# Tile 1's last gate branch, output projection and expert query placed between tile 0's expert rows

## The chip, the cores and the metric

The kernel runs on one core of a Trainium2 chip. The metric is the device time of one execution in microseconds (us); the kernel before took 2857.49 us, the median of 3 runs (2852.1 to 2860.66). A core has five engines with a queue each: TensorE (PE; its weight loads are shown as PEld), VectorE (DVE), ScalarE (ACT), GpSimd (POOL) and SyncE (SP), and 16 DMA engines that all transfers share.

## The reference, cut to what matters

One step of a decoder layer for 256 prompt rows and 8 sample rows, all in fp32. Three branches (a short convolution, attention over a memory, differential attention) each give Y_b; each is gated by its own sigmoid, and the sum goes through W_o. Then comes a feed-forward part with 16384 single-neuron experts: 8 heads choose 16 experts per row, so each row reads 128 rows of `peer_u` and 128 of `peer_v`, 2048 floats each.

```python
x = x + (g[:, :, 0] * y_conv + g[:, :, 1] * y_diff + g[:, :, 2] * y_mem) @ w_o
h = rms_norm(x, norm2_w)
q = (h @ w_peer_q).reshape(n, 8, 2, 128)
s1, s2 = q[:, :, 0] @ sub_keys[0].T, q[:, :, 1] @ sub_keys[1].T
# top 16 of s1, of s2, then the 16 best of the 256 sums: idx, gate = softmax
a = einsum('nhkd,nd->nhk', peer_u[idx], h)
x = x + einsum('nhk,nhkd->nd', gate * gelu(a), peer_v[idx])
```

## The kernel before, in words

The 264 rows are three tiles: tile 0 and tile 1 of the prompt (128 rows each) and the 8 sample rows. Activations lie transposed, 128 features on the partitions and 264 rows in the free dimension, and the weights are the stationary operand. All weights come in blocks of 256 columns through two slots of `wring` (2 MB a block, SP's queue, packets of 1 KB); the weights of the three branch outputs come through two slots of `bwring` (1 MB a block).

A **gate unit** (`gate_chunk`, 48 of them) is 16 products for 128 columns of the gate and 8 for the same columns of the branch's output; ACT takes the sigmoid, DVE multiplies and adds (the merge). The y products of a unit wait until the unit before is merged. Units 0 to 31 run with the attention between them; units 32 to 47, the differential branch, run alone in `branch(2, ...)`. Then `linear` runs W_o (16 **chunks** of 128 columns, 16 products each, `turner` transposing each result back to rows), the norm, and the expert query W_pq (16 chunks, `score` multiplying each by the sub keys). Two chunks of W_pq give the scores of one head.

From there the expert stage runs tile 0's 8 heads, then tile 1's 8 (16 groups of 16 expert picks), and the sample rows in between. DVE's `route` chooses the experts of a head. POOL gathers one row of `peer_u` for each of 128 partitions (`gather_u`, 1 MB) and one of `peer_v` (`gather_v`, 1 MB), in one order in which the V rows follow the U rows by `V_LEAD` = 28. DVE's `dot` multiplies a U row with h; TensorE's `add_rows` multiplies a V row by a diagonal matrix of weights (4 products of 512 columns) and sums in PSUM. A slot is free again when the dot (`u_used`) or the products (`v_used`) are done. There are 4 U slots (`UR`) and 8 V slots (`ER`), the latter in the memory of `wring`, `hT` and `oreg`, so the first V row waits for the last chunk of W_pq.

What sets the order is the order in which each engine's program is written out; between engines only semaphores order the work. The slots of `wring` are refilled when both chunks or units of a block are done (`chunk_full`, `y_full`).

## Time and profile before

| | |
|---|---|
| median of 3 runs | 2857.49 us |
| the profiled execution | 2857.79 us |
| its span, first to last instruction | 2855.9 us |
| busy: PE, PEld, DVE, ACT, POOL | 87%, 56%, 49%, 12%, 36% of the span |
| DMA | 913.67 MB, mean 320 GB/s |
| gathers' queue (q0), weights' queue (q1) | 63.0% and 20.3% of 16 engines' span |

The shares are means over a first half in which TensorE is nearly always busy and a second half in which the DMA engines are. What a change is worth is therefore read from the windows by stage, and the price of a transfer from the rows on the queues.

### The profile page before, as it was taken

What the parts mean: (1) busy time and instruction counts of PE and PEld (TensorE: products, weight loads), DVE (VectorE), ACT (ScalarE), POOL (GpSimd) and SP (SyncE); (2) the same over time, 40 slices, a digit from 0 to 9 for tenths busy, and PEclk for the clock granted to TensorE, in tenths of its full rate; (3) what the DMA queues carried; (4) which work ended last, traced back from release to release, by engine and by line L of the source; (5) the groups of instructions that cost most, each with busy time, mean ns of one, the idle gap of its engine ahead of it and who ended that gap; (6) DMA issues with size and microseconds to landing.
All of it is one profiled execution on the core that took longest, in us unless ns stands there. A gap on an engine that the chain in (4) does not pass through costs nothing.

```text
span 2855.9 us, 28287 instructions
## 1 busy us (share of the span) xinstructions
PE 2478.5 (87%) x9241; PEld 1592.3 (56%) x9241; DVE 1390.6 (49%) x2168; ACT 355.1 (12%) x760; POOL 1038.9 (36%) x952
## 2 busy tenths in 40 slices
PE   6899999979999999999998687777899587777777
PEld 4777788868766668888776333232333133223333
DVE  2365566862112213000057687876555655556543
ACT  2111000012221111000120211101011011111010
POOL 1165566020122210000015556556445443555442
PEclk9999999989999999999999899999899889999999
DMA  5499999594598975443459999999999989999999
GB/s 156 153 335 319 316 337 335 192 332 153 195 339 322 330 275 180 155 138 119 146 200 355 401 421 417 417 417 411 422 422 416 413 360 422 418 421 417 421 422 376
DMA packets 305393, 913.67 MB, mean 320 GB/s; under 512 B 15634, under 2 KB 195946, under 8 KB 236652
## 3 DMA queue, kind: packets, MB, share of 16 engines
q0 software_dynamic: 122304, 723.48, 63.0%
q1 hardware_dynamic: 182980, 188.92, 20.3%
q8 instruction: 47, 0.77, 0.1%
q14 instruction: 62, 0.51, 0.1%
HBM read 905.80 MB, written 6.56 MB: 319 GB/s over the span
## 4 chain that ended last, share of the span: by engine, by line
PE 53%; DMA 25%; DVE 12%; issue 5%; POOL 4%; ACT 1%; DVEq 0%; POOLq 0%; ACTq 0%; SPq 0%
PE ps L573 20%; PE ps L651 12%; DMA sb_S<-in_peer_u_dram,sb_ring 10%; DMA sb_bregion<-in_peer_u_dram,sb_ring 6%; PE ps L663 6%; PE ps L878 4%; DMA sb_mkv<-in_peer_u_dram,sb_ring 3%; PE ps L641 3%; PE ps L751 2%; DVE sb_bregion L1765 2%; DMA sb_wring<-in_w_in_dram 2%; DVE sb_S L1765 2%; DMA sb_S<-in_peer_v_dram,sb_ring 1%; POOL sb_bregion L486 1%; POOL sb_wring L486 1%
## 5 line engine op out<-in xcount | busy, mean ns | idle before, releaser
L878 PE MATMUL ps<-sb_wring,sb_ring 128*128 128x512 f32 x992 | 462.7, 617 | 129.7 <-DMA sb_wring<-in_peer_v_dram,sb_ring 80.8
L573 PE MATMUL ps<-sb_hT,sb_wring 128*128 128x264 f32 x2304 | 533.4, 393 | 18.2 <-DMA sb_wring<-in_w_peer_q_dram 8.7
L573 PEld LDWEIGHTS ps<-sb_hT,sb_wring 128*128 128x128 f32 x2304 | 442.2, 193 | 101.5 <-issue 23.1
L878 PEld LDWEIGHTS ps<-sb_wring,sb_ring 128*128 128x128 f32 x992 | 189.0, 197 | 404.2 <-issue 270.4
L1765 DVE CUSTOM_DVE_ANT_0 sb_bregion<-sb_bregion,sb_rows 128x2048 f32<-128x2048 f32 x128 | 293.6, 2294 | 228.7 <-DMA sb_bregion<-in_peer_u_dram,sb_ring 221.6
L651 PE MATMUL ps<-sb_hT,sb_wring 128*128 128x264 f32 x1536 | 365.8, 389 | 9.2 <-issue 6.8
L651 PEld LDWEIGHTS ps<-sb_hT,sb_wring 128*128 128x128 f32 x1536 | 286.5, 190 | 74.8 <-issue 27.7
L486 POOL DMA_INDIRECT sb_bregion<-in_peer_u_dram,sb_ring x132 | 187.2, 1419 | 280.2 <-DVEq L1183 228.0
L878 PE MATMUL ps<-sb_hT,sb_ring 128*128 128x512 f32 x496 | 234.9, 623 | 46.2 <-DMA sb_hT<-in_peer_v_dram,sb_ring 35.0
L878 PE MATMUL ps<-sb_oreg,sb_ring 128*128 128x512 f32 x496 | 223.4, 597 | 39.8 <-DMA sb_oreg<-in_peer_v_dram,sb_ring 37.2
L1150 ACT ACTIVATE sb_ring<-sb_ident,sb_ring 128x128 f32<-128x128 f32 x248 | 99.6, 402 | 909.5 <-PE ps L878 702.1
L1765 DVE CUSTOM_DVE_ANT_0 sb_S<-sb_S,sb_rows 128x2048 f32<-128x2048 f32 x64 | 146.7, 2292 | 107.1 <-DMA sb_S<-in_peer_u_dram,sb_ring 102.7
L1765 DVE CUSTOM_DVE_ANT_0 sb_mkv<-sb_mkv,sb_rows 128x2048 f32<-128x2048 f32 x64 | 146.7, 2292 | 105.2 <-DMA sb_mkv<-in_peer_u_dram,sb_ring 101.9
L878 PEld LDWEIGHTS ps<-sb_hT,sb_ring 128*128 128x128 f32 x496 | 95.4, 198 | 183.7 <-issue 134.7
L486 POOL DMA_INDIRECT sb_wring<-in_peer_v_dram,sb_ring x128 | 160.1, 1251 | 84.8 <-PE ps L878 43.6
L878 PEld LDWEIGHTS ps<-sb_oreg,sb_ring 128*128 128x128 f32 x496 | 91.5, 190 | 168.5 <-issue 148.6
L486 POOL DMA_INDIRECT sb_mkv<-in_peer_u_dram,sb_ring x66 | 101.6, 1540 | 135.6 <-DVEq L1183 120.0
L518 POOL COPY sb_ring<-sb_ring 128x16 int32<-128x16 int32 x16 | 17.2, 1077 | 346.1 <-DVEq L1183 346.0
L663 PE MATMUL ps<-sb_oreg,sb_bregion 128*128 128x264 f32 x512 | 122.1, 388 | 0.0
L573 PE MATMUL ps<-sb_conv,sb_wring 128*128 128x264 f32 x512 | 116.3, 387 | 2.1 <-DVEq L1183 1.8
L641 PE MATMUL ps<-sb_wring,sb_bregion 128*128 128x256 f32 x512 | 110.7, 379 | 0.0
L663 PEld LDWEIGHTS ps<-sb_oreg,sb_bregion 128*128 128x128 f32 x512 | 96.4, 190 | 25.4 <-issue 9.4
(349 smaller groups left out, 2530.2 us busy)
## 6 DMA issues: line engine op xcount, KB each, us to landing
sb_wring<-in_w_in_dram SPq DMA_DIRECT2D x52, 2048.0 KB, 13.3
sb_ring<-in_cache_k_dram POOLq DMA_DIRECT2D x64, 512.0 KB, 6.5
sb_mkv<-in_cache_k_dram POOLq DMA_DIRECT2D x64, 512.0 KB, 6.8
sb_mkv<-in_cache_v_dram POOLq DMA_DIRECT2D x48, 512.0 KB, 6.9
sb_rows<-in_cache_v_dram POOLq DMA_DIRECT2D x47, 512.0 KB, 7.0
sb_wring<-in_w_mem_kv_dram SPq DMA_DIRECT2D x8, 2048.0 KB, 8.8
sb_wring<-in_w_o_dram SPq DMA_DIRECT2D x8, 2048.0 KB, 8.1
sb_wring<-in_w_peer_q_dram SPq DMA_DIRECT2D x8, 2048.0 KB, 13.7
```

What stands on the lines that cost most here:

```text
L486: nc.gpsimd.indirect_dma_start(dst, None, table, bass.IndirectOffsetOnAxis(ap=idx, axis=0)).then_inc(landed, 16)
L518: st(nc.gpsimd.tensor_copy(uidx[:, g % 4, :], idx_flat[:, g * TOPK:(g + 1) * TOPK]))
L573: last = mm(ps[:, (2 * r + c) % 4, 0:NT], wring[:, r, k, c * P:(c + 1) * P], rhs[:, k, :], start=(k == 0), stop=(k == KC - 1))
L641: last = mm(ps[:, 2 * r + t, 0:BLK], memT[:, k, t * P:(t + 1) * P], wring[:, r, k, :], start=(k == 0), stop=(k == KC - 1))
L651: last = mm(ps[:, c, 0:NT], wring[:, r, k, c * P:(c + 1) * P], hT[:, k, :], start=(k == 0), stop=(k == KC - 1))
L663: last = mm(ps[:, 2, 0:NT], bwring[:, r, k, c * P:(c + 1) * P], operand[:, k, :], start=(k == 0), stop=(k == BC - 1))
L751: last = mm(ps[g * QUAD:g * QUAD + w.shape[1], 6 + q, :], w, v_slots[page_slot(p)][:, q * 512:(q + 1) * 512], start=first, stop=final)
L878: last = mm(ps[:, 4 * t + q, :], diag[:, k % 4, :], e_slots[v % ER][:, q * 512:(q + 1) * 512], start=False, stop=q_stop, skip_group_check= ...
L1150: st(A_(diag[:, k % 4, :], ident[:, :], ACT.Copy, scale=wexp[:, g % 4, j:j + 1]))
L1765: st(V.tensor_tensor_reduce(out=u_slots[n % UR], in0=u_slots[n % UR], in1=h2, scale=1.0, scalar=0.0, op0=ALU.mult, op1=ALU.add, accum_out= ...
```

## The change: what it does

The last gate branch, W_o, the norm and W_pq are run for tile 0 alone first (`width=P`, 128 columns). Then the expert stage of tile 0 begins, and the same steps for tile 1 and the samples (the last 136 columns, `LATE`) are written between tile 0's expert rows. The weights of the three steps are fetched a second time for that (`branch_stream(3)`, and `stream` for `w_o` and `w_pq` again). TensorE, ACT and DVE each get a `late_item(n)` that is called at dot number n: a gate unit at each of the dots 0 to 15, merged on DVE two dots later; a chunk of W_o at dots 19, 21, ... 49; the norm at 53 to 60; a chunk of W_pq at dots 58, 60, ... 88. TensorE's expert rows follow the dots by `V_LAG` = 4.

Since `wring`, `bwring`, `hT` and `oreg` stay in use, the homes of the gathered rows change: U rows have three homes until U row 100 and four from there; V rows have four until V row `v_before(96)`, nine from there. The accumulation of tile 0 and the sample rows uses PSUM banks 0 to 3, that of tile 1 banks 4 to 7, and the late steps banks 4 to 7 before that. Tile 0's heads are routed two to a group of 16 dots at first, and the sample's heads and rows move to later groups.

TensorE at the start of the expert stage, before: behind the last score of W_pq (`mkv` holds the sub keys, `zst` the chunk) come zeros into the four banks (the row with `ring` alone), and then V rows only, out of `wring`, `hT` and `oreg`.

```order
L856 MATMUL ps<-sb_mkv,sb_zst 128x128 x2
L856 MATMUL ps<-sb_mkv,sb_zst 8x128
L578 REGISTER_ALU
L578 COMPARE_AND_BRANCH
L870 MATMUL ps<-sb_ring 128x512 x4
L878 MATMUL ps<-sb_wring,sb_ring 128x512 x16
L878 MATMUL ps<-sb_hT,sb_ring 128x512 x8
L878 MATMUL ps<-sb_oreg,sb_ring 128x512 x8
L878 MATMUL ps<-sb_wring,sb_ring 128x512 x16
```

After, at the same place: the zeros are followed by gate units (`hT` with `wring`, then `oreg` with `bregion`, which is `bwring`), 136 columns wide.

```order
L910 MATMUL ps<-sb_mkv,sb_zst 128x128
L633 REGISTER_ALU
L633 COMPARE_AND_BRANCH
L922 MATMUL ps<-sb_ring 128x512 x4
L953 MATMUL ps<-sb_hT,sb_wring 128x136 x16
L959 MATMUL ps<-sb_oreg,sb_bregion 128x136 x8
L953 MATMUL ps<-sb_hT,sb_wring 128x136 x16
```

Further on, some eight chunks into W_o (`conv` holds the merged rows): a chunk, its transposes, and two V rows from the new homes in turn.

```order
L969 MATMUL ps<-sb_conv,sb_wring 128x136 x16
L977 MATMUL ps<-sb_ident,sb_zst 128x128
L977 MATMUL ps<-sb_ident,sb_zst 8x128
L930 MATMUL ps<-sb_rows,sb_ring 128x512 x4
L930 MATMUL ps<-sb_oreg,sb_ring 128x512 x4
L969 MATMUL ps<-sb_conv,sb_wring 128x136 x16
L977 MATMUL ps<-sb_ident,sb_zst 128x128
L977 MATMUL ps<-sb_ident,sb_zst 8x128
L930 MATMUL ps<-sb_conv,sb_ring 128x512 x4
L930 MATMUL ps<-sb_S,sb_ring 128x512 x4
```

So where V rows stood one behind the other, a V row now also stands behind a chunk's wait for its weight block.

DVE at the first dots, before: from the end of head 0's route (the `ring` row) four dots, then the route of head 1.

```order
L1731 TENSOR_TENSOR sb_ring<-sb_ring 128x16
L1765 ISA sb_bregion,sb_ring<-sb_bregion,sb_rows 128x2048
L1765 ISA sb_ring 128x1
L1765 ISA sb_bregion,sb_ring<-sb_bregion,sb_rows 128x2048
L1765 ISA sb_ring 128x1
L1765 ISA sb_mkv,sb_ring<-sb_mkv,sb_rows 128x2048
L1765 ISA sb_ring 128x1
L1765 ISA sb_S,sb_ring<-sb_S,sb_rows 128x2048
```

After: three dots, then from the third on a merge of a gate unit behind each dot (`zst` with `ps`, then into `conv`).

```order
L1931 TENSOR_TENSOR sb_ring<-sb_ring 128x16
L1966 ISA sb_rows,sb_ring<-sb_rows 128x2048
L1966 ISA sb_ring 128x1
L1966 ISA sb_rows,sb_ring<-sb_rows 128x2048
L1966 ISA sb_ring 128x1
L1966 ISA sb_rows,sb_ring<-sb_rows 128x2048
L1966 ISA sb_ring 128x1
L1990 TENSOR_TENSOR sb_zst<-sb_zst,ps 128x136
L1991 TENSOR_TENSOR sb_conv<-sb_conv,sb_zst 128x136
L1966 ISA sb_rows,sb_ring<-sb_rows 128x2048
L1966 ISA sb_ring 128x1
```

So the dots from the fourth on now stand behind a merge, which waits for TensorE's gate unit.

The core of the diff (the same steps of ACT, the new homes' bookkeeping and the sample rows' new places are left out):

```diff
+        XR = [rows[:, 0, 0:D], bregion[:, 0:D], oflat[:, MERGED:MERGED + D]]
+        HR = [rows[:, 0, D:2 * D], bregion[:, D:2 * D], hflat[:, 0:D]]
+        SC = [mkv[:, 0, :], cflat[:, MERGED:MERGED + D], cflat[:, MERGED + D:MERGED + 2 * D]]
+        n2_w = [cflat[:, 0:D], mkv[:, 0, :]]
+        u_homes = [rows[:, 1, 0:D], rows[:, 1, D:2 * D], rows[:, 2, 0:D], mkv[:, 0, :]]
+        v_homes = [rows[:, 2, D:2 * D], oflat[:, 0:D], cflat[:, 0:D], work] + w_slots + [hflat[:, D:2 * D]]
...
+        G_QKV, G_CONV, G_MEM, G_GATE, G_O, G_PQ, G_GATE2, G_O2, G_PQ2 = 0, 16, 28, 36, 60, 68, 76, 84, 92
+        C_QKV, C_CONV, C_MEM, C_O, C_PQ, C_O2, C_PQ2, C_END = 0, 32, 56, 72, 88, 104, 120, 136
...
+        UNITS = 48
+        LATE, LN = slice(P, NT), NT - P
...
+        V_LEAD, V_LEFT, V_LAG = 28, 12, 4
...
+        def homes_of(total, narrow, wide, widened):
+
+            at = [n % narrow if n < widened else (n - widened + narrow) % wide for n in range(total)]
+            use = [sum(e == h for e in at[:n]) for n, h in enumerate(at)]
+            earlier = [max([e for e in range(n) if at[e] == h], default=None) for n, h in enumerate(at)]
...
+        U_WIDE = 100
+        V_WIDE = v_before(96)
+        u_at, u_use, u_earlier = homes_of(U_SLOTS + PH, 3, 4, U_WIDE)
+        v_at, v_use, v_earlier = homes_of(V_SLOTS, 4, len(v_homes), V_WIDE)
...
+        GATE_AT = {i: i for i in range(16)}
+        MERGE_AT = {n + 2: i for n, i in GATE_AT.items()}
+        O_AT = {19 + 2 * m: m for m in range(17)}
+        ADD_AT = {n + 1: m - 1 for n, m in O_AT.items() if m}
+        NORM_AT = 53
+        PQ_AT = {58 + 2 * m: m for m in range(17)}
...
+                elif b == 3:
+                    for r in range(NR):
+                        sp.wait_ge(s["chunk_full"], C_O2 - 2 * (NR - 1 - r))
+                        fetch(r, w_in, gate_col[2] + r * BLK)
+                        branch_weights(b, r, r)
...
+            branch_stream(3)
+            sp.wait_ge(s["y_full"], 64)
+            sp.dma_start(XR[1], A["x_prompt"][0, P:2 * P, :]).then_inc(s["x_late"], 16)
+            sp.dma_start(XR[2][0:TS], A["x_sample"].rearrange("b t d -> (b t) d")).then_inc(s["x_late"], 16)
+            stream(8, w_o, 0, C_O2, ("y_full", 64))
+
+            sp.wait_ge(s["idx_ready"], PH)
+            sp.dma_start(n2_w[1], A["norm2_w"][0:1, :].to_broadcast([P, D])).then_inc(s["n2_again"], 16)
...
             def gather_u(n, idx):
-                pool.wait_ge(s["u_used"], n + 1)
-                gather(peer_u, u_slots[n % UR], idx, u_landed[n % UR])
-
-            def gather_v(n, idx):
-                pool.wait_ge(s["v_used"], n + 1)
-                gather(peer_v, e_slots[n % ER], idx, e_landed[n % ER])
+
+                if u_earlier[n] is not None:
+                    pool.wait_ge(s["u_used"], u_earlier[n] + 1)
+                elif n == U_WIDE:
+                    pool.wait_ge(s["h2_ready"], 3)
+                gather(peer_u, u_homes[u_at[n]], idx, u_landed[u_at[n]])
...
+            def gather_v(v, idx):
+
+                if v == 0:
+                    pool.wait_ge(s["h2_ready"], 1)
+                if v_earlier[v] is not None:
+                    pool.wait_ge(s["v_used"], v_earlier[v] + 1)
+                elif v == V_WIDE:
+                    pool.wait_ge(s["chunk_full"], C_END)
+                gather(peer_v, v_homes[v_at[v]], idx, e_landed[v_at[v]])
...
-                            gate_chunk(b, r, c, i * (2 * NR) + (16 * b + 2 * g0 + 2 * r + c), operand, i * 16 + 16 * (g + 1), ready=ready)
+                            gate_chunk(b, r, c, i * (2 * NR) + (16 * b + 2 * g0 + 2 * r + c), operand, i * 16 + 16 * (g + 1), ready=ready, width=P)
...
-            linear(G_O, 8, C_O, merged, turner(C_O, R_O))
+            linear(G_O, 8, C_O, merged, turner(C_O, R_O, TILES[0:1]), P)
...
+            def late_unit(i):
+
+                q, r, c, pair = UNITS + i, i // 2 % NR, i % 2, i // 4
+                if c == 0:
+                    pe.wait_ge(w_landed[r], 16 * (G_GATE2 // NR + pair + 1))
+                pe.wait_ge(s["gate_done"], q + 1)
+                for k in range(KC):
+                    last = mm(ps[:, 4 + c, 0:LN], wring[:, r, k, c * P:(c + 1) * P], hT[:, k, LATE], start=(k == 0), stop=(k == KC - 1))
+                last.then_inc(s["gate_full"], 1)
+                pe.wait_ge(s["y_taken"], q + 2)
+                if c == 0:
+                    pe.wait_ge(bw_landed[r], 16 * (12 + pair + 1))
+                for k in range(BC):
+                    last = mm(ps[:, 6, 0:LN], bwring[:, r, k, c * P:(c + 1) * P], oT_diff[:, k, LATE], start=(k == 0), stop=(k == BC - 1))
+                last.then_inc(s["y_full"], 1)
...
+            def late_chunk(m, g0, c0, rhs):
+
+                r, c, pair = m // 2 % NR, m % 2, m // 4
+                if c == 0:
+                    pe.wait_ge(w_landed[r], 16 * (g0 // NR + pair + 1))
+                pe.wait_ge(s["chunk_taken"], c0 + m + 3)
+                for k in range(KC):
+                    last = mm(ps[:, 4 + c, 0:LN], wring[:, r, k, c * P:(c + 1) * P], rhs[:, k, LATE], start=(k == 0), stop=(k == KC - 1))
+                last.then_inc(s["chunk_full"], 1)
...
+            def late_item(n):
+
+                if n in GATE_AT:
+                    late_unit(GATE_AT[n])
+                if n in O_AT:
+                    m = O_AT[n]
+                    if m == 0:
+                        pe.wait_ge(s["merge_ready"], 2)
+                    if m < 16:
+                        late_chunk(m, G_O2, C_O2, merged)
+                    if m:
+                        late_turn(m - 1)
+                if NORM_AT <= n < NORM_AT + 4:
+                    late_norm(4 * (n - NORM_AT))
+                if n in PQ_AT:
+                    m = PQ_AT[n]
+                    if m == 0:
+                        pe.wait_ge(s["h2T_taken"], 2 * KC)
+                    if m < 16:
+                        late_chunk(m, G_PQ2, C_PQ2, hT)
+                    if m:
+                        late_score(m - 1)
+
...
+                    add_zero(0, False, True).then_inc(s["yo_full"], 1)
+                    pe.wait_ge(s["rows_taken"], 2 + R_END)
+                    pe.wait_ge(s["chunk_taken"], 4 + C_END)
+                    add_zero(1, True, False)
...
+            for n in range(U_SLOTS):
+                late_item(n)
+                for v in range(v_before(n - V_LAG), v_before(n + 1 - V_LAG)):
+                    expert(v)
...
+            def late_merge(i):
+
+                q = UNITS + i
+                dve.wait_ge(s["gate_done"], q + 3)
+                dve.wait_ge(s["y_full"], q + 1)
+                st(TT(zst[:, q % 2, 0:LN], zst[:, q % 2, 0:LN], ps[:, 6, 0:LN], ALU.mult))
+                st(TT(merged[:, i, LATE], merged[:, i, LATE], zst[:, q % 2, 0:LN], ALU.add))
+                signal("y_taken")
...
+            ROUTE_AT = {(0, 3): 1, (0, 9): 2, (1, 3): 3, (1, 9): 4, (2, 3): 5, (2, 9): 6, (3, 3): 7}
+            ROUTE_AT.update({(g - 1, 3): g for g in range(PH, 2 * PH)})
...
-                    dot(u_slot(g, j), h2_rows[:, g // PH, :], act_a[:, g % 4, j:j + 1])
+                    dot(u_slot(g, j), HR[g // PH], act_a[:, g % 4, j:j + 1])
+                    late_item(u_slot(g, j))
```

## Rows read from the trace of the kernel before

**Rows 1.** Windows by stage: length, busy us, granted clock, DMA share, GB/s.

```profile
1122.00:1293.00 171.00, 171.00 (x769) 145.70 (x767) 13.79 (x32) 6.26 (x16) 1.29 (x2) 1.00 0.49 160
...
1293.00:1418.00 125.00, 121.10 (x561) 101.40 (x560) 10.25 (x33) 6.26 (x16) 0.00 (x0) 1.00 0.42 135
...
1418.00:1450.00 32.00, 29.42 (x114) 20.70 (x114) 10.26 (x11) 15.59 (x25) 0.00 (x0) 0.73 0.19 63
...
1450.00:1471.00 21.00, 19.50 (x94) 15.84 (x95) 9.43 (x42) 3.30 (x11) 0.24 (x2) 1.00 0.47 150
...
1471.00:2856.00 1385.00, 1090.95 (x2590) 480.79 (x2588) 855.74 (x1486) 160.68 (x350) 704.99 (x543) 0.94 0.99 409
```

**Rows 2.** DMA queues, 1471 to 2856 us: packets, MB, share of 16 engines.

```profile
q0 software_dynamic: 76032, 553.68, 96.8%
...
q1 hardware_dynamic: 10058, 11.63, 2.5%
```

**Rows 3.** DMA queues, 2350 to 2820 us, gathers alone.

```profile
q0 software_dynamic: 27095, 197.32, 101.1%
```

**Rows 4.** Chain of waits, 1100 to 1700 us: start, us, engine, line.

```profile
1122.13 7.12 PE ps L651 x32
...
1129.25 3.56 PE ps L663 x16
...
1294.77 14.50 PE ps L573 x64
...
1418.88 12.51 PE ps L558 x48
...
1440.06 6.88 DVE sb_rows L1663 x3
```

**Rows 5.** TensorE timeline rows and one line's durations (min/median/max ns).

```profile
1458.27 0.61 PE L856 MATMUL ps<-sb_mkv,sb_zst 128*128 128x128 f32 x4
...
L856 PE MATMUL ps<-sb_mkv,sb_zst x96: 272/275/372, 1450.1 to 1581.4; 128*128 128x128 f32 x64, 128*8 128x128 f32 x32
...
2315.22 7.03 PE L878 MATMUL ps<-sb_hT,sb_ring 128*128 128x512 f32 x16
...
2322.09 7.03 PE L878 MATMUL ps<-sb_oreg,sb_ring 128*128 128x512 f32 x16
```

**Rows 6.** DMA queues and issues, 1100 to 1600 us (KB, us to landing).

```profile
q1 hardware_dynamic: 57856, 58.72, 36.5%
...
sb_wring<-in_w_o_dram SPq DMA_DIRECT2D x8, 2048.0 KB, 8.1
```

**Rows 7.** Timeline around the first gather: start, us, engine, line; idle before it.

```profile
1459.93 0.49 DVE L1678 MAX8 sb_mkv<-sb_conv 128x8 f32<-128x128 f32 x2 [9.77 <-ACTq L983]
...
1470.95 1.03 POOL L486 DMA_INDIRECT sb_bregion<-in_peer_u_dram,sb_ring  x1 [0.95 <-POOL sb_ring L518]
...
1477.26 2.29 DVE L1765 CUSTOM_DVE_ANT_0 sb_bregion<-sb_bregion,sb_rows 128x2048 f32<-128x2048 f32 x1 [7.23 <-DMA sb_bregion<-in_peer_u_dram,sb_ring]
```

**Rows 8.** DMA rates and queue, 1142 to 1285 us, weights alone, 40 slices.

```profile
GB/s 49 369 348 114 0 0 53 368 348 111 0 0 72 367 348 93 0 0 70 368 349 93 0 0 80 365 348 86 0 0 92 365 348 74 0 0 110 369 108 0
...
q1 hardware_dynamic: 20688, 20.97, 45.6%
```

**Rows 9.** DMA queues and issues, 1508 to 1546 us, weights between gathers.

```profile
q0 software_dynamic: 1707, 12.41, 80.1%
...
q1 hardware_dynamic: 2800, 2.83, 22.4%
...
sb_wring<-in_w_peer_q_dram SPq DMA_DIRECT2D x2, 2048.0 KB, 27.8
```

**Rows 10.** Window in the expert stage, 2290 to 2310 us.

```profile
2290.00:2310.00 20.00, 14.75 (x28) 6.47 (x29) 9.18 (x7) 0.80 (x2) 2.55 (x3) 0.73 0.54 213
```

**Rows 11.** Windows where TensorE waited for w_pq, and just behind.

```profile
1542.00:1546.00 4.00, 0.03 (x1) 0.03 (x1) 2.73 (x4) 0.00 (x0) 0.94 (x1) 0.50 1.03 410
...
1546.00:1552.00 6.00, 6.00 (x19) 4.85 (x20) 5.24 (x19) 0.00 (x0) 3.73 (x2) 0.68 1.02 395
```

More of the change, by code:

```diff
@@ L854, in score @@
                 pe.wait_ge(s["rows_taken"], m + (R_PQ + 1))
-                for t, (first, n) in enumerate(TILES):
-                    last = mm(ps[0:n, 4 + q % 2, t * P:(t + 1) * P], zst[:, q % 2, first:first + n], skT[:, q % 2, :], start=True, stop=True)
-                last.then_inc(s["tr_full"], 1)
-            linear(G_PQ, 8, C_PQ, hT, score)
+                mm(ps[:, 4 + q % 2, 0:P], zst[:, q % 2, 0:P], skT[:, q % 2, :], start=True, stop=True).then_inc(s["tr_full"], 1)
+            linear(G_PQ, 8, C_PQ, hT, score, P)
             pe.wait_ge(s["rows_taken"], 64 + 2)
@@ L890, in spread_row @@
                 for q in range(4):
-                    last = mm(ps[:, 4 + q, :], ident[0:TS, b:b + 1].broadcast_to([TS, P]), h2_rows[0:TS, 2, q * 512:(q + 1) * 512], start=True, stop=True)
+                    last = mm(ps[:, q, :], ident[0:TS, b:b + 1].broadcast_to([TS, P]), HR[2][0:TS, q * 512:(q + 1) * 512], start=True, stop=True)
                 last.then_inc(s["spread_full"], 1)
-            SPREADS = {v_before(own_u_slot(b)) - ER: b for b in range(TS)}
-            TURN = v_before(u_slot(OWN_HEAD - 1, 8)) - ER
@@ new lines, in late_score, with late_norm @@
+            def late_score(m):
+                pe.wait_ge(s["chunk_taken"], C_PQ2 + 4 + m + 1)
+                pe.wait_ge(s["rows_taken"], R_PQ2 + m + 1)
+                for t, (first, n) in enumerate(LATE_TILES):
+                    last = mm(ps[0:n, 6 + m % 2, t * P:(t + 1) * P], zst[:, m % 2, first:first + n], skT[:, m % 2, :], start=True, stop=True)
+                last.then_inc(s["tr_full"], 1)
+            def late_norm(k0):
+                if k0 == 0:
+                    pe.wait_ge(s["x1_rows"], 2)
+                for k in range(k0, k0 + 4):
+                    if k >= 4:
+                        pe.wait_ge(s["h2T_taken"], KC + k - 3)
+                    for (first, n), x in zip(LATE_TILES, XR[1:]):
+                        last = nc.tensor.transpose(ps[:, 4 + k % 4, first:first + n], x[0:n, k * P:(k + 1) * P], ident[0:n, 0:n])
+                    last.then_inc(s["h2T_full"], 1)
@@ L904, in _ @@
                     spread_row(SPREADS[v])
-                add_rows(v, v, 0)
-            add_zero(0, False, True).then_inc(s["yo_full"], 1)
-            pe.wait_ge(s["own_w_ready"], 1)
-            for b in range(TS):
-                v = own_v_slot(b)
-                pe.wait_ge(e_landed[v % ER], 16 * (v // ER + 1))
-                for q in range(4):
-                    last = mm(ps[0:TS, 4 + q, :], wz[:, b, :], e_slots[v % ER][:, q * 512:(q + 1) * 512], start=(b == 0), stop=(b == TS - 1))
-                last.then_inc(s["v_used"], 1)
@@ L916, in _ @@
-            pe.wait_ge(s["y_ready"], 2)
-            add_zero(1, True, False)
-            for v in range(PH * TOPK + TS, V_SLOTS):
-                add_rows(v, v - TS, 1, q_stop=(v == V_SLOTS - 1))
+                if own_v_slot(0) <= v < own_v_slot(TS):
+                    b = v - own_v_slot(0)
+                    if b == 0:
+                        pe.wait_ge(s["own_w_ready"], 1)
+                    pe.wait_ge(e_landed[v_at[v]], 16 * (v_use[v] + 1))
+                    for q in range(4):
+                        last = mm(ps[0:TS, q, :], wz[:, b, :], v_homes[v_at[v]][:, q * 512:(q + 1) * 512], start=(b == 0), stop=(b == TS - 1))
+                    last.then_inc(s["v_used"], 1)
+                else:
+                    add_rows(v, pick_of(v), v // (PH * TOPK), q_stop=(v == V_SLOTS - 1))
@@ L922, in _ @@
+            add_zero(0, True, False)
+            for n in range(U_SLOTS):
+                late_item(n)
+                for v in range(v_before(n - V_LAG), v_before(n + 1 - V_LAG)):
+                    expert(v)
+            for v in range(v_before(U_SLOTS - V_LAG), V_SLOTS):
+                expert(v)
         @block.scalar
@@ new lines, in late_scores, with late_norm @@
+            def late_scores(m):
+                act.wait_ge(s["tr_full"], R_PQ2 + m + 1)
+                if m == 0:
+                    act.wait_ge(s["scores_clear"], 1)
+                for t, (_, n) in enumerate(LATE_TILES):
+                    st.run(A_(SC[1 + t][0:n, m * P:(m + 1) * P], ps[0:n, 6 + m % 2, t * P:(t + 1) * P], ACT.Copy))
+                st.settle()
+                act.sem_inc(s["rows_taken"], 1)
+            def late_norm(k0):
+                for k in range(k0, k0 + 4):
+                    act.wait_ge(s["h2T_full"], KC + k + 1)
+                    st(A_(hT[:, k, LATE], ps[:, 4 + k % 4, 0:LN], ACT.Copy, scale=cols[:, 56 + k:57 + k]))
+                    act.sem_inc(s["h2T_taken"], 1)
@@ new lines, in late_rows @@
+            def late_rows(m):
+                if m == 0:
+                    dve.wait_ge(s["x_late"], 32)
+                dve.wait_ge(s["tr_full"], R_O2 + m + 1)
+                for t, (_, n) in enumerate(LATE_TILES):
+                    part = XR[1 + t][0:n, m * P:(m + 1) * P]
+                    st.run(TT(part, ps[0:n, 6 + m % 2, t * P:(t + 1) * P], part, ALU.add))
+                st.settle()
+                signal("rows_taken")
+                if m == 15:
+                    signal("x1_rows")
```

319 lines of the change are left out of this document (197 added, 122 removed).

## The prediction

> **What bounds the kernel now.** I read the windows by stage first [rows 1]. The reader is to see two different kernels in one. From 1122 to 1471 us TensorE is busy nearly all the time (171.0 of 171.0 us in the last gate branch) and the DMA engines stand at a share of 0.49, 0.42, 0.19 and 0.47. From 1471 us to the end it is the other way round: DMA share 0.99 and 409 GB/s over 1385 us. The queue rows of that stretch [rows 2] say what fills it: 553.68 MB of gathers (528 of 1.05 MB: 264 U, 264 V) and 11.63 MB of the last weights. A stretch with gathers alone [rows 3] gives their price: 197.32 MB in 470 us, 419.8 GB/s, 2.50 us each, at a share of 101%, so nothing fits between them for nothing. By that, the gathers alone take 553.68/0.4198 = 1319 us of the 1385, the weights 11.63/0.335 = 35 (rate below), and 31 us are lost.
>
> So the end is set by two numbers: when the first gather starts, and how much the DMA engines must move after it, plus what they idle.
>
> **What the change removes ahead of the first gather.** In the last gate branch, W_o and the expert query the prompt's first 128 rows go alone, so each matmul streams 128 columns instead of 264. A product of this type is two matmul instructions. The chain [rows 4] gives 7.12 us for 32 of 264 columns, 0.2225 each; four of 128 columns, each with a new 128-wide weight, span 0.61 us with 0.275 for the last [rows 5], so (0.61-0.275)/3 = 0.112 each. The cost halves and the weight loads stay hidden.
> - Last branch: a unit is 7.12 + 3.56 = 10.68 us, 16 units 171; after, 85.5. Two units (10.7 us) use a 3 MB weight block, about 9.4 us at the rate below, so TensorE stays the bound. Saved 85.5.
> - W_o, from 1294.77 to 1418.88 [rows 4]: 124.1 us, of which the chunks, 14.50 us for two, are 116. That becomes 58, the 8 beside it stays. A block lands in 8.1 us [rows 6] and its two chunks now take about 7.7, so I add 4. After 70; saved 54.
> - Norm and first route: 1418.88 to the first gather at 1470.95 [rows 7] is 52.1 us. The transposes shrink from 12.5 to about 8 us. Two of the three row products (6.88 us for all [rows 4]) leave the path, and the query's first chunk no longer waits for them: about 5 us after the transposes its first scores are out, 4 more for the second chunk, then the route and the issue that take 11.0 us (1459.93 to 1470.95). After 28; saved 24.
>
> Sum 163.5: the first gather comes at 1307.5 instead of 1470.95. I hold this to 12 us.
>
> **What it adds behind the first gather.** The weights of the three steps are read again for 136 columns: 58.72 MB, the very amount that the hardware queue moved for them once [rows 6]. Two loads (x and the norm weights, 2.2 MB) move there too, and about 8.5 MB of w_pq is still to come when gathers start, against 11.6 before. Together 69.4 MB.
>
> The price per byte is the disputed term. Alone, 20.97 MB took a share of 45.6% of 143 us, 322 GB/s, and the best slice shows 369 [rows 8]. Between gathers [rows 9], 2.83 MB took 22.4% of 38 us; the 12.41 MB of gathers need 29.6 us alone, so the weights cost 8.45 us, 335 GB/s. A gain below nothing is excluded, since the engines stood at 102% there. I take 335, the row nearest to the new mix: 207 us. The ends are 215 (322) and 188 (369).
>
> [...]
>
> **New waits and idle.** DVE waits at a merge for a gate unit. Behind it stand the dots, behind these the release of U homes (three instead of four until U row 100) and POOL's next gathers. TensorE waits at a unit or chunk for its weights. Behind it stand the expert rows, the release of V homes (four instead of eight until the late chunks end) and, since POOL issues in order, the next U too. While gathers are queued a weight block crawls: 27.8 us for 2 MB [rows 9]. The cover is that then the homes fill, the gathers stop, and the weights get the engines. The DMA engines thus stay busy, as long as one of two weight blocks is under way.
> - End of the query, 5 us: three dots, then merge 0 holds DVE until unit 0.
> - Gate units, 9: TensorE 48 x 0.119 = 5.7 us a unit, DMA 1.57 MB/335 + one U = 7.2, DVE a dot of 2.29 [rows 7] and a merge below 1. But two routes of 10 us hold merges and so a block's release (3 each), and W_o's fetch starts only behind the last unit (3).
> - Dots 17 to 28, no V yet, 5: DVE 11 dots with their row adds at 2.7 and two routes, 50 us, against 52 of DMA.
> - From dot 28, 27 chunks at every second dot, 12: TensorE has a chunk of 3.8, a turn of 0.4 and 2.07 expert rows of 3.44 us (two rows in 6.87, [rows 5]), 11.3 us; DMA has 4.07 gathers and 1.05 MB, 13.3. At 85% each wait of TensorE shows partly: 3% of 360 us. Bounds 0 and 40.
> - Norm between expert rows, 4.
>
> New idle 35, bounds 0 and 90. Of the 31 lost before, the 9 us at 2290 to 2310 (share 0.54, [rows 10]), where tile 1's first row waited for the sample's output, should go, as the sample's sums now use other banks. 22 stay (tail, slower gathers beside routes).
>
> **Sum.** 1307.5 + 1319 + 207 + 22 + 35 = 2890.5 us of span. The profiled execution took 1.9 us more than its span (2857.79 against 2855.9), and the median of the runs, 2857.49, is the same; so 2892 us, 1.2% slower. In one line: some 163 us earlier at the gathers, 172 us more to move behind them, and more idle than is freed.
>
> **Rivals.**
> 1. Weight packets interleaved with gathers cost no more than gathers' bytes, and no new idle appears. For it: the share row of mixed traffic is one short stretch. At 420 GB/s the 69.4 MB take 165 us: 1307.5 + 1319 + 165 + 22 + 1.9 = 2815; with a third of the new idle and 385 GB/s, about 2840, faster. It decides from 350 GB/s on with under 10 us of new idle. Against it: [rows 8, 9], three rates below 370. [...] Chance 0.17.
> 2. It cancels: 335 GB/s, and the cover holds everywhere (new idle 0): 2857, no change. For it: DMA share 1.01 with 12 homes. Against it: seven homes, TensorE at 85%. Chance 0.17.
> 3. TensorE becomes the bound between dots 28 and 90. When it waited for w_pq its granted clock fell to 0.50, the 1.2 GHz level, and was 0.68 over the 6 us after [rows 11]. A chunk and two rows cost 22.6 us at that level against 13.3 of DMA. A third of 27 at it adds 84 us, some 20 of them as idle already counted: about 2955. Against it: before, with gaps of TensorE throughout, the mean behind 1471 us was 0.94 [rows 1]. Chance 0.12.
>
> The Trainium skill's page "TensorE: Matmul & The Clock Gate", section "Loop structure matters more than you think", warns of loops that wait for a DMA between matmuls, as the array then runs cold. The trace agrees where TensorE waited for w_pq (0.50); that it recurs at each late chunk no run here shows.
>
> **How the numbers follow.** Forecast 0.54 (2870 to 2930), rivals 0.17, 0.17, 0.12. A measurement of this kernel tells about 0.3%, 8.6 us, from no change. Faster, below 2849: rival 1, 0.17. The same: rival 2, 0.17. Slower: forecast and rival 3, 0.66. The range leaves out the far half of rivals 1 and 3: 2842 to 2940.
>
> **What would show it.** First gather at 1296 to 1320; a unit of the dense branch in 5.4 us; 128-column matmuls 0.112 apart. A hardware queue with 66 to 72 MB behind the first gather at 320 to 350 GB/s of its share; the software queue with the same 553.7 MB. DMA share about 0.96 from first gather to end. The stall near 2290 gone. The late part done near 1950, gathers alone behind it at 418 to 420. I am wrong if the first gather is later than 1325 (weights then bound the dense part), if weights reach 400 GB/s beside gathers, or if the DMA share between dots 28 and 96 is below 0.85 (rival 3) or above 0.99 (rival 2).

## The result and the profile after

The changed kernel takes 2943.7 us (median of 4 runs, 2936.68 to 2948.63), the kernel before 2855.31: ratio 1.0306, 95% interval 1.0278 to 1.0333. It is slower, as forecast, but by 88 us where 35 were forecast; 2943.7 lies outside the range. The profiled execution's span is 2940.9 us.

The chain of waits in the dense part and POOL's timeline at the first gather (start, us, engine, line; counterparts of [rows 4, 7]):

```profile
1115.14 12.61 DMA sb_wring<-in_w_in_dram
...
1135.06 3.57 PE ps L706 x32
1138.63 1.79 PE ps L718 x16
...
1237.96 9.31 DMA sb_wring<-in_w_o_dram
...
1307.05 1.03 POOL L534 DMA_INDIRECT sb_rows<-in_peer_u_dram,sb_ring  x1 [0.92 <-POOL sb_ring L572]
```

A unit of the last gate branch takes 5.36 us instead of 10.68, and the first gather comes at 1307.05 instead of 1470.95, 164 us earlier. From there to the end, the DMA queues and three windows (columns as in [rows 1, 2]):

```profile
q0 software_dynamic: 76032, 553.68, 82.9%
q1 hardware_dynamic: 67178, 71.46, 13.3%
...
1307.00:1540.00 233.00, 170.84 (x1338) 165.07 (x1337) 114.10 (x254) 19.52 (x54) 41.81 (x34) 0.89 0.94 324
1540.00:1973.00 433.00, 366.34 (x1475) 225.94 (x1475) 186.93 (x288) 66.09 (x164) 166.40 (x136) 0.91 0.95 373
1973.00:2941.00 968.00, 751.51 (x1605) 303.15 (x1603) 578.71 (x1015) 103.58 (x222) 457.98 (x375) 0.92 0.97 402
```

The windows are those of dots 0 to 28, 28 to 92 and 92 to the end. A full stretch reads 1.01 [rows 3], so a queue's time is its share of the 1634 us divided by 1.01: gathers 1341, weights 215. The rest, 2940.9 - 1307.05 - 1341 - 215, is 78 us in which the DMA engines idle; by window, 233 x 0.07/1.01 = 16, then 26 and 38 (the shares are rounded, which makes 1, 2 and 5 us). The same sum for the kernel before [rows 2] is 1471 + 1327 + 34 + 24.

Where the idle is can be seen at two places. First the late query, in the chain of waits, POOL's timeline and three windows:

```profile
1886.23 38.68 DMA sb_wring<-in_w_peer_q_dram
...
1924.95 6.88 PE ps L969 x32
1931.84 0.54 PE ps L985 x4
1932.38 7.06 PE ps L930 x16
1939.44 3.71 PE ps L969 x32
...
1936.82 0.94 POOL L534 DMA_INDIRECT sb_rows<-in_peer_v_dram,sb_ring  x1 [18.61 <-PE ps L930]
...
1797.00:1814.00 17.00, 0.57 (x3) 0.49 (x3) 7.04 (x9) 0.00 (x0) 3.90 (x3) 0.62 1.03 400
1814.00:1825.00 11.00, 11.00 (x47) 8.13 (x47) 2.30 (x2) 1.51 (x5) 0.21 (x1) 0.80 0.26 84
1925.00:1938.00 13.00, 13.00 (x50) 9.55 (x51) 2.87 (x5) 1.51 (x5) 0.94 (x1) 0.77 0.13 52
```

A 2 MB block crawled beside the gathers for 38.68 us. TensorE waited, the four V homes filled, and POOL stopped. The prediction's cover was that the weights then get the engines. They did not: POOL had issued its last gathers at 1801 and 1917 us, and those still in the queue kept the engines until 1812 and 1926 us. The queues from 1797 to 1812 us and then from 1913 to 1926 us, weights in the second line of each pair:

```profile
q0 software_dynamic: 706, 5.13, 83.3%
q1 hardware_dynamic: 949, 0.96, 18.6%
...
q0 software_dynamic: 728, 5.31, 98.4%
q1 hardware_dynamic: 120, 0.11, 2.6%
```

So the block lands about when the last gathers do. From 1812 to 1818 us the block behind it has the engines for itself; at 1925 us it was the last block and none follows. Then no transfer is left: no slot and no home comes free before TensorE has run the chunk, the scores and an expert row. The window behind the wait at 1925 has a mean granted clock of 0.77, between the levels of 1.2 GHz (0.50) and 2.4 GHz, and the first chunk takes 6.88 us where the next takes 3.71. For 13 us the DMA share is 0.13. The same stands at 1814 to 1825 us (share 0.26), where the wait before it still had a share of 1.03.

Second, waits and windows near the end, where the kernel before has a share of 1.01:

```profile
ACT sb_ring L1295 <- DVEq L1386: 37.0, 1, 37.0
POOL sb_wring L534 <- PE ps L930: 34.0, 3, 31.9
...
2560.00:2700.00 140.00, 125.05 (x267) 52.49 (x266) 74.26 (x98) 15.21 (x32) 67.06 (x57) 0.89 1.01 419
2700.00:2765.00 65.00, 34.01 (x73) 14.65 (x72) 30.69 (x61) 7.06 (x15) 20.53 (x18) 0.74 0.75 306
```

65 x 0.26/1.01 = 17 us are lost. ScalarE waits 37 us for the weights of a group's picks (`w_ready`, from VectorE), TensorE waits for ScalarE, and POOL for a home that TensorE frees.

### The profile page after: what moved, and what is told of

Read it like the earlier page. It is cut to its first block, busy times and chain, and to the rows that moved or that the text cites. A ratio compares the mean times of both kernels' runs of the same rounds, so it can differ in the third digit from the quotient of the medians.

```text
span 2940.9 us, 32343 instructions
## 1 busy us (share of the span) xinstructions
PE 2510.9 (85%) x11033; PEld 1692.1 (58%) x11033; DVE 1398.7 (48%) x2218; ACT 372.9 (13%) x843; POOL 998.7 (34%) x951
## 4 chain that ended last, share of the span: by engine, by line
PE 52%; DMA 27%; DVE 13%; issue 4%; POOL 2%; ACT 1%; DVEq 0%; ACTq 0%; POOLq 0%; SPq 0%
PE ps L628 16%; DMA sb_rows<-in_peer_u_dram,sb_ring 10%; PE ps L706 10%; PE ps L930 7%; DMA sb_wring<-in_w_peer_q_dram 5%; PE ps L718 5%; DVE sb_rows L1966 4%; DMA sb_wring<-in_w_o_dram 3%; DMA sb_mkv<-in_peer_u_dram,sb_ring 3%; PE ps L969 3%; PE ps L696 3%; DMA sb_wring<-in_w_in_dram 3%; PE ps L806 2%; DMA sb_rows<-in_peer_v_dram,sb_ring 1%; DVE sb_mkv L1966 1%
## 5 line engine op out<-in xcount | busy, mean ns | idle before, releaser
L628 PE MATMUL ps<-sb_hT,sb_wring 128*128 128x264 f32 (+1 forms) x2304 | 473.1, 367 | 16.7 <-DMA sb_wring<-in_w_peer_q_dram 10.0
L534 POOL DMA_INDIRECT sb_rows<-in_peer_u_dram,sb_ring x223 | 278.1, 1247 | 490.6 <-DVEq L1386 425.5
L1966 DVE CUSTOM_DVE_ANT_0 sb_rows<-sb_rows 128x2048 f32<-128x2048 f32 x121 | 277.4, 2293 | 321.5 <-DMA sb_rows<-in_peer_u_dram,sb_ring 314.6
L930 PE MATMUL ps<-sb_wring,sb_ring 128*128 128x512 f32 x640 | 302.5, 624 | 98.7 <-ACTq L1296 54.0
L706 PE MATMUL ps<-sb_hT,sb_wring 128*128 128x264 f32 (+1 forms) x1536 | 310.8, 353 | 11.1 <-issue 6.8
L1966 DVE CUSTOM_DVE_ANT_0 sb_rows<-sb_rows,sb_bregion 128x2048 f32<-128x2048 f32 x96 | 220.1, 2293 | 174.7 <-DMA sb_rows<-in_peer_u_dram,sb_ring 168.6
L930 PE MATMUL ps<-sb_S,sb_ring 128*128 128x512 f32 x296 | 138.1, 610 | 22.2 <-DMA sb_S<-in_peer_v_dram,sb_ring 11.4
L930 PE MATMUL ps<-sb_rows,sb_ring 128*128 128x512 f32 x296 | 142.5, 627 | 14.2 <-DMA sb_rows<-in_peer_v_dram,sb_ring 10.5
L930 PE MATMUL ps<-sb_conv,sb_ring 128*128 128x512 f32 x296 | 138.0, 610 | 14.3 <-DMA sb_conv<-in_peer_v_dram,sb_ring 14.3
L930 PE MATMUL ps<-sb_oreg,sb_ring 128*128 128x512 f32 x296 | 137.2, 607 | 12.0 <-DMA sb_oreg<-in_peer_v_dram,sb_ring 8.3
L696 PEld LDWEIGHTS ps<-sb_wring,sb_bregion 128*128 128x128 f32 x512 | 97.3, 190 | 13.2
```

What stands on the lines that cost most here:

```text
L534: nc.gpsimd.indirect_dma_start(dst, None, table, bass.IndirectOffsetOnAxis(ap=idx, axis=0)).then_inc(landed, 16)
L628: last = mm(ps[:, (2 * r + c) % 4, 0:width], wring[:, r, k, c * P:(c + 1) * P], rhs[:, k, 0:width], start=(k == 0), stop=(k == KC - 1))
L696: last = mm(ps[:, 2 * r + t, 0:BLK], memT[:, k, t * P:(t + 1) * P], wring[:, r, k, :], start=(k == 0), stop=(k == KC - 1))
L706: last = mm(ps[:, c, 0:width], wring[:, r, k, c * P:(c + 1) * P], hT[:, k, 0:width], start=(k == 0), stop=(k == KC - 1))
L930: last = mm(ps[:, 4 * t + q, :], diag[:, k % 4, :], v_homes[v_at[v]][:, q * 512:(q + 1) * 512], start=False, stop=q_stop, skip_group_check ...
L1966: st(V.tensor_tensor_reduce(out=row, in0=row, in1=h2, scale=1.0, scalar=0.0, op0=ALU.mult, op1=ALU.add, accum_out=out))
```

## The experiments

For each, the span of its profile is split as above, from its own first gather on, and the idle by stretches of dots (all us, rounded). The changed kernel's idle between dots 92 and 176, 10 us, stands beside the sample's routes.

| run | first gather | gathers | weights | idle | dots 0 to 28 | 28 to 92 | 92 to 176 | 176 to end | span |
|---|---|---|---|---|---|---|---|---|---|
| before | 1471 | 1327 | 34 | 24 | 6 | 1 | 10 | 7 | 2855.9 |
| after | 1307 | 1341 | 215 | 78 | 18 | 25 | 10 | 25 | 2940.9 |
| e1_thin | 1315 | 1355 | 59 | 151 | 90 | 30 | 8 | 23 | 2879.8 |
| e2_wide | 1308 | 1339 | 194 | 59 | 27 | 0 | 8 | 24 | 2900.4 |
| e3_weigh | 1304 | 1344 | 216 | 81 | 18 | 39 | 8 | 16 | 2945.1 |
| e4_fetch | 1307 | 1343 | 215 | 84 | 18 | 32 | 9 | 25 | 2948.7 |
| e7_before_out | 1463 | 1328 | 34 | 16 | 6 | 1 | 1 | 8 | 2841.3 |
| e8_few_products | 1312 | 1337 | 216 | 48 | 4 | 12 | 8 | 24 | 2912.7 |
| e9_thin_few | 1312 | 1343 | 59 | 117 | 59 | 23 | 10 | 25 | 2830.8 |
| e10_pace | 1312 | 1339 | 214 | 61 | 18 | 10 | 8 | 25 | 2925.4 |
| e12_weigh2 | 1310 | 1342 | 216 | 64 | 17 | 28 | 11 | 8 | 2931.2 |
| e11_three | 1308 | 1335 | 214 | 29 | 17 | 1 | 3 | 8 | 2886.1 |
| e13_gate_whole | 1388 | 1340 | 138 | 75 | 26 | 16 | 9 | 24 | 2941.3 |
| e14_wide_three | 1311 | 1331 | 193 | 40 | 28 | 5 | 0 | 8 | 2874.3 |

The first expectations speak of 98 us of idle: that is 1634 - 1319 - 217, with the gathers at the price of the prediction and the weights' share not divided by 1.01.

**Are the bytes the price? (e1_thin)** One line for the blocks, a like one for the branch:

```diff
-                sp.dma_start(wring[:, r], src[:, :, ds(col, BLK)])
+                sp.dma_start(wring[:, r, 0:2], src[:, 0:2, ds(col, BLK)])
```

> The second reading of the weights moves an eighth of its bytes: of each block the first 2 of 16 row groups (of a branch block 1 of 8), in packets of 1 KB as before; the products run on what lies in the rest of the block, so tile 1's and the sample's results are left wrong. Everything else, all waits and all products, stays. Theory A (time behind the first gather is bytes over their rate, plus idle): 58.7 x 7/8 = 51.4 MB fewer at the 329 GB/s measured beside gathers are 156 us; the 98 us of idle may shrink or grow by 30: 2788 us, 2760 to 2820, first gather unchanged at 1307. Rival B (the 48 late products and their waits on TensorE, VectorE and GpSimd hold the gathers back, whatever the bytes): less than half of that, above 2865, with the DMA share between the first gather and 1945 us well below 0.9.

2873.24 us, 1.0055 of before (1.0033 to 1.0076): 70 us gained, less than half of 156. Theory A falls, and rival B holds: the DMA share from the first gather to 1945 us is 0.82. The weights' time did fall by 156 us, but 73 came back as idle, 72 of them before dot 28, and 14 with the gathers. The thin kernel's windows say what holds it then, among the gate units and in the late query:

```profile
1367.00:1540.00 173.00, 138.13 (x1054) 132.77 (x1053) 111.07 (x253) 14.73 (x37) 37.32 (x30) 0.90 0.55 194
...
1680.00:1845.00 165.00, 162.97 (x689) 97.99 (x688) 65.39 (x63) 35.89 (x89) 82.13 (x59) 0.98 0.92 352
```

Among the gate units the DMA share is 0.55, since a dot there waits for a unit, and a U row for a dot. In the late query TensorE is busy 163 of 165 us.

**And the products? (e8_few_products, e9_thin_few)** e8: the late loops over `KC` and `BC` run over 2 and 1. e9: that and e1's edit.

> All weight bytes of the second reading are moved, but each late product on TensorE runs over an eighth of its rows (2 of 16 row groups, a branch product 1 of 8), which leaves out most of tile 1's and the sample's sums; waits, order and copies stay. It is the fourth corner of a square with the changed kernel (all bytes, all products: 2944), the thin reading (an eighth of the bytes: 2873) and the run with both cut. Theory G (the weights alone set the pace; the products matter only as holes: a block lands, TensorE runs its chunk at the low clock for 6.9 us, and only then frees a home): without products the holes of 8 to 11 us at 1816 and 1929 go, weights and gathers stay, 1307 + 1355 + 217 + 25 = about 2905. Rival H (TensorE's products are the second bound, as high as the bytes): 2875 or less.

2913.54 us, 1.0206 (1.0175 to 1.0236): 30 us, near theory G's 2905. The weights' time stays and the idle falls from 78 to 48: the products cost by the idle that they leave behind waits and among the gate units. They are not all of a hole, though. Behind a wait of 18.55 us one of 11 us is left, where an expert row of 5.04 us (the next takes 3.60) stands ahead of the first free V home, at a mean granted clock of 0.72:

```profile
1903.00:1914.00 11.00, 9.77 (x23) 4.94 (x24) 1.30 (x5) 1.51 (x5) 1.45 (x2) 0.72 0.04 10
```

> Both cut: an eighth of the second reading's bytes and an eighth of the late products' rows; waits, order and copies stay. If bytes and products are two bounds of nearly one height, each cut alone showing little, both together free the whole stage: first gather 1307 + gathers 1319 + 22 MB at 329 GB/s 67 + old idle 22 + 20 for VectorE's merges and routes = 2735 (2715 to 2765). If a third thing holds the stage (the chain of waits gate, merge, dot, one unit per dot; or four V homes and three U homes), more than 2790.

2831.48 us, 0.9907 (0.9892 to 0.9922). Not 2735: a third thing holds. Half of its idle lies before dot 28, most of that among the gate units:

```profile
1367.00:1497.00 130.00, 38.91 (x148) 29.80 (x146) 105.98 (x247) 13.95 (x34) 31.34 (x27) 0.56 0.65 237
...
POOL sb_rows L539 <- DVEq L1391: 133.8, 21, 47.6
DVE sb_zst L1995 <- ACTq L1314: 45.7, 1, 45.7
```

VectorE is busy 106 of 130 us with routes, dots and merges; ahead of that it stood 45.7 us before the first merge (1328 to 1374 us), which waits for gate unit 0 behind the query on TensorE. So even with nearly nothing to read or multiply, an earlier start of 159 us is worth 25.

**A cheaper packet (e2_wide)**

```diff
-                sp.dma_start(wring[:, r], src[:, :, ds(col, BLK)])
+                dst = wring[:, r].rearrange("p k n -> p (k n)").rearrange("p (k n) -> p k n", n=2 * BLK)
+                sp.dma_start(dst, src[:, 8 * r:8 * r + 8, ds(col - r * BLK, 2 * BLK)])
```

> The second reading moves the same bytes in packets of 2 KB: a pair of blocks is read as 8 row groups of 512 columns each in place of 16 of 256 (a branch pair as 4 of 512), so the late products use the wrong weights for tile 1 and the sample; bytes, waits and products stay. Theory A1 (a weight byte costs what its packets cost, and a 2 KB packet takes less than two of 1 KB): the hardware queue's 217 us of share for 71.5 MB behind the first gather fall towards the gathers' own rate, 420 GB/s, that is to 170 to 195, and the time to 2900 to 2925. Rival A2 (the price is per byte, from the mix of reads): 217 us stay, time within 9 us of 2944. Rival A3 (longer packets take larger turns from the gathers, blocks land sooner, TensorE waits less): share as in A2 but idle 98 falls by 10 to 25.

2902.25 us, 1.0152 (1.0129 to 1.0175), 41 us faster than the changed kernel. A1 and A3 both hold: the weights take 194 instead of 215 us and the idle falls by 19, with none left between dots 28 and 92 and 9 more ahead of them. Queue, issues and TensorE's waits between dots 28 and 92, of the changed kernel (1540 to 1973 us; waits to 1945) and then of this one (1536 to 1934):

```profile
q1 hardware_dynamic: 24055, 25.34, 17.7%
...
sb_wring<-in_w_o_dram SPq DMA_DIRECT2D x3, 2048.0 KB, 33.4
...
PE ps L969 <- DMA sb_wring<-in_w_peer_q_dram: 32.6, 3, 16.4
...
PE ps L969 <- DMA sb_wring<-in_w_o_dram: 15.1, 3, 6.6
```

```profile
q1 hardware_dynamic: 12275, 25.50, 17.0%
...
sb_wring<-in_w_o_dram SPq DMA_DIRECT2D x3, 2048.0 KB, 28.8
...
PE ps L978 <- DMA sb_wring<-in_w_o_dram: 2.9, 1, 2.9
```

25.34 MB in 76.6 us are 331 GB/s; 25.50 in 67.7 are 377. A block of w_o lands 4.6 us sooner, and TensorE then waits 2.9 us in all for weights, against 47.7.

**The late fetch (e4_fetch)** The first two w_pq blocks are asked for ahead of `sp.wait_ge(s["idx_ready"], PH)` and the norm weights.

> Only the first two blocks of the late query's weights are fetched ahead of the norm weights' second load and of the wait for the last route of tile 0. Theory E (TensorE's wait of 16.4 us for w_pq at 1797 to 1813 is the late start of its fetch, and lets the DMA engines idle for 9 us at 1800 to 1845): that wait falls below 5 us and the time by 6 to 9, to 2936. Rival F (the blocks crawl beside the gathers whenever they are asked for, 24 us to landing, and the idle is the V homes' that fill behind any chunk): the wait shrinks but the DMA share of the stretch and the time stay, 2940 to 2948.

2948.55 us, 1.0323 (1.0305 to 1.0341): no gain, as rival F has it, though the wait did not shrink either: its longest is 18.0 us. The blocks land in 36.9 us there (median of 8, 1540 to 1980 us). The order of the loads is not the cause; a block asked for beside gathers crawls.

**The pace of the chunks (e10_pace)**

```diff
-        O_AT = {19 + 2 * m: m for m in range(17)}
+        O_AT = {19 + (5 * m + 1) // 2: m for m in range(17)}
-        NORM_AT = 53
-        PQ_AT = {58 + 2 * m: m for m in range(17)}
+        NORM_AT = 61
+        PQ_AT = {66 + (5 * m + 1) // 2: m for m in range(17)}
```

> The late chunks stand at every two and a half dots in place of every second (W_o at dots 19 to 59, norm at 61, W_pq at 66 to 106), and what waits for their end is set 16 dots later (the fourth U home, the other V homes, the sample's normed rows). Theory G: a block is asked for four dots before its use, 26.6 us at 13.3 us for two dots, and lands in 32; with five dots the time is 33 us and the waits and the holes behind them go: idle between dots 28 and 92 falls from 32 us to under 12, the time to 2924 (2915 to 2932). Rival I (each late chunk costs a fixed amount, or the four V homes do, and lasting longer costs the same or more): 2940 to 2960.

2930.98 us, 1.0259 (1.0244 to 1.0274): 13 us gained, inside theory G's range. Its reason is only half right. The idle between dots 28 and 92 fell to 10 us, under the 12 foreseen; three kernels with the old pace and the same program up to there (the changed kernel, e3, e12) have 25, 39 and 28. But TensorE still waits for weights, 55 us in sum:

```profile
PE ps L969 <- DMA sb_wring<-in_w_peer_q_dram: 30.5, 3, 12.4
PE ps L969 <- DMA sb_wring<-in_w_o_dram: 24.7, 2, 13.3
```

The waits stayed and less idle stands behind them. Why a wait at this pace leaves a smaller hole no run shows.

**The stall near dot 238 (e3_weigh, e12_weigh2)**

```diff
-                    if j == 6 and g >= 2:
+                    if j == (3 if g >= 12 else 6) and g >= 2:   # e12: 2 in place of 3
                         weigh(g - 1)
```

> Only the weights of the groups 11 to 14 are worked out three dots earlier (behind the fourth dot of the next group instead of the seventh). Theory C (the stall at 2715 to 2750 us, 35 us at a DMA share of 0.52, comes from V pick 208 needing group 13's weights, which VectorE makes behind dot 238, while nine V homes let GpSimd issue U rows only up to dot 238): three dots earlier leave three more pairs of gathers in flight, 15 us, so the stall is gone but for a few us and the time is 2944 - 14 = 2930 (2924 to 2936). Rival D (the stall comes from the sample's eight output rows or from the loads of the last tile, not from the weights): the stall stays and the time is within 5 us of 2944.

2940.45 us, 1.0292 (1.0272 to 1.0312): not told from the changed kernel. In its trace dots 238 to 240 took 17 us instead of 25: at the fourth dot a route of 10.5 us stands ahead of the weights. So behind the third:

> Only the weights of the groups 11 to 14 are worked out behind the third dot of the next group, that is ahead of the route that stands behind the fourth (in the earlier try they came behind that route, 10.5 us, and the stall only shrank from 25 us between dots 238 and 240 to 17). Theory C: the stall is made by V pick 208 waiting for group 13's weights while nine V homes hold GpSimd's U rows back; now the weights come some 20 us earlier, dots 238 to 240 take 5 to 8 us as in the kernel before, and the time is 2944 - 16 = 2928 (2920 to 2934). Rival D: the stall has another cause or moves to the next group: above 2938.

2925.88 us, 1.0248 (1.0229 to 1.0267), 18 us faster than the changed kernel. The window where that had a share of 0.52 (2715 to 2750 us), here:

```profile
2715.00:2750.00 35.00, 26.15 (x55) 11.55 (x56) 25.82 (x55) 4.01 (x10) 12.10 (x10) 0.79 1.02 422
```

**All three (e11_three)** Pace, weights behind the third dot, and

```diff
-        OWN_ROUTES = {(8, 6): 0, (8, 9): 1, (8, 13): 2, ...}
+        OWN_ROUTES = {(g, j): 2 * (g - 7) + (j > 9) for g in range(7, 11) for j in (7, 11)}
```

> Three edits together: late chunks at every two and a half dots (2931 alone), the weights of the groups 11 to 14 behind the third dot, and the sample's eight routes two a group over the groups 7 to 10 in place of three, three and two over 8 to 10. If the idle is the sum of separate holes, 2931 - 16 for the stall near dot 238 - 6 for the routes = 2909 (2900 to 2916), still slower than before. If the holes hide one another (a hole mended lets the next wait show), 2918 to 2930.

2894.05 us, 1.0155 (1.0128 to 1.0182), a little below the range. The holes add up: against e10 the stall's 17 us are gone and about 5 of the 8 between dots 92 and 176, near the 6 for the routes. Another 9 went between dots 28 and 92, where its program is e10's, so neither edit explains them; the profiled execution is also the fastest of five (2887.92 us). In this window it has no idle left:

```profile
1540.00:1973.00 433.00, 364.21 (x1434) 216.18 (x1433) 199.46 (x297) 67.24 (x161) 168.69 (x144) 0.92 1.01 396
```

**One part undone (e13_gate_whole)** The last branch at 264 columns before the first gather (with the copies, merges and fetches that follow from it):

```diff
-operand, i * 16 + 16 * (g + 1), ready=ready, width=P)
+operand, i * 16 + 16 * (g + 1), ready=ready)
-        GATE_AT = {i: i for i in range(16)}
-        O_AT = {19 + 2 * m: m for m in range(17)}
+        GATE_AT = {}
+        O_AT = {3 + 3 * m: m for m in range(17)}
```

> One part of the change is undone: the last gate branch runs for all 264 columns ahead of the first gather, its weights are read once, and no gate unit stands between the dots; W_o's late chunks stand at every third dot from 3 to 51, norm and query as in the changed kernel. By bytes and idle: first gather 1307 + 85.5 = 1392; gathers 1341; 46 MB of weights at 329 GB/s 139; idle 78 less the 20 to 28 of the gate's stretch, 50 to 58: 2922 to 2930 with the 2 us around the span, 14 to 22 faster than the changed kernel. Rival: the gate's weights fill DMA time that is idle anyway while few gathers can run, so undoing it gives back the 85 us and gains less: 2945 or more.

2953.95 us, 1.0361 (1.0340 to 1.0381): the rival. The weights' time fell by 77 us and the start came 81 later, but the idle stayed, 75 us. Where the gate units were, W_o's chunks now stand between few gathers:

```profile
1420.00:1568.00 148.00, 85.46 (x554) 79.27 (x555) 84.89 (x181) 12.05 (x31) 41.19 (x26) 0.78 0.84 299
```

So reading the gate's 25 MB again cost no more than the earlier start gave. e1 agrees: with those bytes cut, the idle before dot 28 rose from 18 to 90 us. What W_o's or W_pq's second reading costs by itself no run shows.

**How near can it come? (e14_wide_three)** e11's edits and e2's.

> The three edits and the second reading in 2 KB packets (tile 1's and the sample's late products use the wrong weights, so their results are left wrong). It asks how near the order can come with the holes closed and the cheaper packets: 2902 (packets alone) - 16 for the stall near dot 238 - 6 for the routes = 2880 (2870 to 2892); the slower chunks should add nothing, as no block was waited for there between dots 28 and 92. Then re-reading costs more than the earlier start gives even so. Below 2850 it would beat the kernel before, and the order would only have been badly mended.

2875.71 us, 1.0082 (1.0059 to 1.0105), inside its range. Still slower than before.

**A version that beats both (e7_before_out)** The kernel before, for the stall of [rows 10]:

```diff
-                    if j == 8 and g == OWN_HEAD + 2:
+                    if j == 5 and g == OWN_HEAD + 2:
                         add_output(0)
-                    if j == 14 and g == OWN_HEAD + 2:
+                    if j == 9 and g == OWN_HEAD + 2:
                         add_output(2)
```

> The kernel before, with only the two additions of tile 0's and the sample's sums to the output moved up on VectorE: behind the sixth and tenth dot of group 9 in place of the ninth and fifteenth. The stall of 9 us of DMA at 2290 to 2310 us, where tile 1's first row waits for the sample's sums to be taken, should shrink or go: 2857 - 7 = 2850 (2846 to 2854). Rival: the dots behind the earlier additions wait in turn for TensorE's last sample rows, and the stall only moves: 2857 within 3.

2850.24 us, 0.9977 (0.9966 to 0.9989): 6 us faster, the fastest here that leaves nothing out; the idle between dots 92 and 176 falls from 10 to 1. Its window at the place of the stall:

```profile
2260.00:2320.00 60.00, 51.23 (x112) 21.51 (x112) 34.55 (x58) 6.62 (x15) 24.50 (x24) 0.94 1.01 422
```

## Why the prediction missed, step by step

- **The start: right in sum.** 1307.05 against 1307.5. Its parts were less good: TensorE did not stay the bound in the branch (12.61 us for w_in) nor in W_o (9.31), and the way from W_o to the first gather took 35 us instead of 28; the branch had begun earlier (1115 instead of 1122). That these cancel to half a microsecond is luck.
- **Bytes and their rate: right within the bounds.** 71.46 MB against 69.4, at 71.46/217.3 us = 329 GB/s against 335: 215 us against 207, 8 more. Rival 1 is out: the rate needed for it, 350, is not reached.
- **The gathers: 1341 us against 1319.** The prediction took their price from a stretch of gathers alone. In the kernel before they already come to 1327; these 8 it had left in the old idle of 22. The other 14 are new.
- **The new idle: the step that failed.** Foreseen were 57 us of idle with the old, 49 without the 8 that are the gathers'; measured are 78. Dots 0 to 28: 19 foreseen, 18 found, right. Dots 28 to 92: 12 and 4 for the norm foreseen, 25 found. The cover I named, "the homes fill, the gathers stop, and the weights get the engines", failed: the gathers already issued keep the engines for 8 to 10 us after POOL has stopped, the block lands as they end, and I did not ask what is under way in the moment after. e10 and e2 change when and how long TensorE waits for a block, and leave 10 and 0 us. Dots 92 to 176: nothing was foreseen for the sample's routes in their new groups; 10 us stand there, and 3 in e11, where they are spread.
- **"The stall near 2290 should go": wrong in effect.** The 9 us were not saved: as much idle stands at the sample's routes, and a larger stall came near dot 238. I had asked only which banks the sample's sums use. Their eight V rows were moved from slot 128 to 224, so tile 1's picks 128 to 223 come eight slots earlier than before, while the sample's U rows now push the dots back in groups 12 and 13. Pick 208 needs group 13's weights, made behind dot 238, and nine homes let POOL issue U rows just so far. Here 17 us were lost; e12 shows that the late weights are the cause. That the moved slots made them late is worked out from the order; no run moves the slots back.

Together: 8 + 22 + 21 = 51 us, the difference of 2940.9 from the 2890.5 of the sum; with the gathers' 8 moved out of the idle, 8 + 14 + 29. e11, the same work with the three holes closed, takes 2894, near the forecast time.

Rival 3 did not come: the DMA share between dots 28 and 92 is 0.95, between its marks of 0.85 and 0.99. But the DMA engines are not the only bound. Of the 112 us that bytes and products cost together (2944 to 2831), the bytes alone give back 70 and the products alone 30. Taken singly they give nearly the sum, so the products cost something beside the bytes; the prediction's sum had a place for that only in its idle.

Left open, besides the size of the holes at the slower pace: why the gathers take 14 us more; and how much of the drift in stretches that an edit does not touch (dot 70 at 1808 us in the changed kernel, at 1818 in e3; 25 to 39 us of idle between dots 28 and 92) is chance.
